# Diagonal blocks of a delta-rule inverse: row substitution in place of squaring, and state products with the state as the moving operand

### What does this kernel compute?

```python
decay = exp(where(causal, gc[..., :, None] - gc[..., None, :], -inf))
kb = kc * bc
a_mat = where(strict, einsum('nbhid,nbhjd->nbhij', kb, kc) * decay, 0.0) + eye(C)
u = triangular_solve(a_mat, vc * bc, lower=True, unit_diagonal=True)
w = triangular_solve(a_mat, kb * exp(gc)[..., None], lower=True, unit_diagonal=True)
qk = einsum('nbhid,nbhjd->nbhij', qc, kc) * decay

def step(s, inp):
    v_new = u_i - einsum('bhcd,bhde->bhce', w_i, s)
    o_i = (einsum('bhcd,bhde->bhce', q_i * exp(g_i)[..., None], s)
           + einsum('bhij,bhje->bhie', qk_i, v_new))
    s = (s * exp(g_last)[..., None]
         + einsum('bhcd,bhce->bhde', k_i * exp(g_last - g_i)[..., None], v_new))
```

### What was edited?

1. **Blocks of 16.** "ntr" and levels 1 to 3 are gone. VectorE folds each matrix of diagonal blocks to 128x16 (`compact`, a reduction over the 8 blocks, of which one is not zero in each row). For each row j of the blocks ScalarE picks that row (`pick`: `compact[:, :, j+1:]` scaled by `delta`, one where the row index in the block is j), one TensorE product with `bd16` ("sel") spreads it over the 16 rows of its block, for all 20 matrices at once, and VectorE multiplies it by column j of the solution and adds it to the columns behind j. `solved` is then unfolded to `XT`, and "xtr" turns XT to X for tiles 0 to 3.
2. **State products.** `stream_states` multiplies with 32 columns of keys or queries (16 and 16 zeros, spaced by GpSimd into `spaced`) as the stationary operand on one of four 32-column tiles of TensorE, and the state (128 columns) as the moving one. The result for keys comes out turned, and needs no further turn in ks 4; that for queries ("kst") is copied by ScalarE, and go 4 adds it by a product with the identity.
3. **Filler.** The counts ahead of the stages change. Ahead of the scan there are 96 steps before and after; in A 28 instead of 16, in B 28 instead of 40. In C the 16 memory steps now all stand ahead of ks of tile 2 (before: 9 until there, 7 behind).
4. The semaphores `vtok_mm` and `mkT_mm` become one, the memset of S moves, and GpSimd's level-4 masks wait for `compact_out` instead of `p_mm`.

```diff
-ROUNDS += [("kk", TT - 1)] + [("ntr", _t) for _t in range(TT)]
-for _l in range(1, 7):
-    for _x in ("p", "pt", "x", "xt") if _l < 4 else ("y", "x", "xt"):
-        ROUNDS += [(_x, level_count(_x, _l, _t)) for _t in range(TT if _l < 4 else TT - 1)
-                   if (_x, _l) not in (("pt", 3), ("x", 6))]
+ROUNDS += [("kk", TT - 1)] + [("sel", _j) for _j in range(BLK - 1)] + [("xtr", _t) for _t in range(TT - 1)]
+for _l in (4, 5, 6):
+    for _x in ("y", "x", "xt") if _l < 6 else ("y", "xt"):
+        ROUNDS += [(_x, level_count(_l, _t)) for _t in range(TT - 1)]
...
-FILL_EACH = {"grow": 2, "brow": 1, "ks": 1, "vn": 1, "go": 1, "ds": 1}
-FILL_FIRST = {"gcol": {0: 4}, "qk": {0: 4}, "kk": {4: 1}, "ntr": {0: 2}, "p": {0: 3, 5: 2, 10: 2},
-              "x": {0: 1, 5: 1, 10: 1}, "pt": {n: 1 for n in (1, 2, 3, 4, 6, 7, 8, 9)},
-              "xt": {0: 2, 5: 2, 10: 2, 15: 1, 19: 1}, "y": {0: 5, 4: 5, 8: 2}, "ks": {0: 0}, "vn": {0: 0}}
+FILL_EACH = {"grow": 3, "brow": 2, "ks": 2, "vn": 2, "go": 1, "ds": 2}
+FILL_FIRST = {"gcol": {0: 4}, "qk": {0: 4}, "kk": {4: 3}, "sel": {0: 3, **{n: 1 for n in range(6, 15)}},
+              "xtr": {0: 4}, "y": {0: 4, 4: 5, 8: 3},
+              "ks": {0: 0}, "vn": {0: 0}}
...
+        def block_rows(n):
+            return arena[:, Q0 + 8 * TOK + 320 * n:Q0 + 8 * TOK + 320 * (n + 1)]
+
+        compact, solved = (block_rows(n).rearrange("p (m i) -> p m i", i=BLK) for n in range(2))
+        terms, delta = block_rows(2), block_rows(3)[:, 0:BLK]
+
+        def picked(j):
+            return block_rows(4 + j % 4)[:, 0:TT * H * (BLK - 1 - j)]
...
+        spaced = [arena[:, Q0 + 9 * TOK + 768 * i:Q0 + 9 * TOK + 768 * (i + 1)].rearrange("p (h g x) -> p h g x", h=H, g=4)
+                  for i in range(2)]
...
-            for t in range(TT):
-                fill_before("ntr", t)
-                pe.wait_ge(sem("nd_out"), 2 * t + 2)
-                per_head_transpose("ntr", t, lambda h: PWT[:, t, h, :])
...
-                    per_head("p", level_count("p", level, t), lambda h: PWT[:, t, h, :], lambda h: PW[:, t, h, :])
...
-                        per_head_transpose("pt", n, lambda h: PW[:, t, h, :])
-                for t in range(TT):
-                    update(level, t)
-                for t in range(TT):
-                    update_t(level, t)
+
+            for j in range(BLK - 1):
+                fill_before("sel", j)
+                pe.wait_ge(sem("picked"), j + 1)
+                pe.matmul(bank("sel", j)[:, 0:TT * H * (BLK - 1 - j)], const("bd16"), picked(j), start=True, stop=True
+                          ).then_inc(sem("sel_mm"), 1)
+            for t in range(TT - 1):
+                fill_before("xtr", t)
+                pe.wait_ge(sem("xt0_out"), t + 1)
+                per_head_transpose("xtr", t, lambda h: XT[:, t, h, :])
...
+                    if level == 4:
+                        pe.wait_ge(sem("xtr_out"), t + 1)
...
+            def stream_states(stage, n, rows):
+
+                pe.wait_ge(sem("s0_in"), 48)
+                pe.wait_ge(sem("spaced_out"), 2)
+                b = heads(bank(stage, n)[:, :])
+                for h in range(H):
+                    for e in range(2):
+                        for g in range(4):
+                            mm = pe.matmul(b[32 * g:32 * g + 32, h, :], rows[:, h, g, ST * e:ST * e + 32],
+                                           S0[:, h, 2 * g + e, :], start=e == 0, stop=e == 1,
+                                           tile_position=(0, 32 * g))
+                mm.then_inc(sem(f"{stage}_mm"), 1)
...
-                    pe.wait_ge(sem("kst_out"), 1)
-                    per_head_transpose("ks", n, lambda h: kst_sb[:, h, :])
+                    stream_states("ks", n, spaced[0])
...
+                    if t == 4:
+                        pe.wait_ge(sem("kst_out"), 1)
...
-                        pe.matmul(b[:, h, :], vn_streams[:, h, :], QKD[:, 4, h, :], start=True, stop=False,
-                                  skip_group_check=True)
-                        for j in range(NB):
-                            c = slice(NP + j * ST, NP + (j + 1) * ST)
-                            mm = pe.matmul(b[:, h, j * ST:(j + 1) * ST], S0[:, h, j, :], qkv3[:, h, c],
-                                           start=False, stop=j == NB - 1, skip_group_check=True)
+                        pe.matmul(b[:, h, :], kst_sb[:, h, :], ident, start=True, stop=False)
+                        mm = pe.matmul(b[:, h, :], vn_streams[:, h, :], QKD[:, 4, h, :], start=False, stop=True)
...
+
+            then_wait(dve.tensor_reduce(delta, ident.rearrange("p (b i) -> p i b", i=BLK), AX.X, ALU.add))
...
+                dve.wait_ge(sem("nd_out"), 2 * t + 2)
+                dve.tensor_reduce(compact[:, H * t:H * t + H], PWT[:, t].rearrange("p h (b i) -> p h i b", i=BLK), AX.X,
+                                  ALU.add).then_inc(sem("compact_out"), 1)
+            then_wait(dve.tensor_copy(solved, delta.unsqueeze(1).to_broadcast([P, TT * H, BLK])))
+            for j in range(BLK - 1):
+                n = BLK - 1 - j
+                rows = result("sel", j)[:, 0:TT * H * n].rearrange("p (m i) -> p m i", i=n)
+                term = terms[:, 0:TT * H * n].rearrange("p (m i) -> p m i", i=n)
+                dve.tensor_tensor(term, rows, solved[:, :, j:j + 1].to_broadcast([P, TT * H, n]), ALU.mult
+                                  ).then_inc(sem("sel_out"), 1)
+                dve.wait_ge(sem("sel_out"), j + 1)
+                then_wait(dve.tensor_tensor(solved[:, :, j + 1:], solved[:, :, j + 1:], term, ALU.add))
+            for t in range(TT):
+                dve.tensor_tensor(XT[:, t].rearrange("p h (b i) -> p h b i", i=BLK),
+                                  solved[:, H * t:H * t + H].unsqueeze(2).to_broadcast([P, H, NB, BLK]),
+                                  const("bd16").rearrange("p (b i) -> p b i", i=BLK).unsqueeze(1).to_broadcast([P, H, NB, BLK]),
+                                  ALU.mult).then_inc(sem("xt0_out"), 1)
+            then_wait(dve.memset(S, 0.0))
+            dve.sem_inc(sem("widened"), 1)
...
+            def pick(j):
+
+                if j >= 4:
+                    act.wait_ge(sem("sel_mm"), j - 3)
+                act.activation(picked(j).rearrange("p (m i) -> p m i", i=BLK - 1 - j), compact[:, :, j + 1:], ACT.Copy,
+                               scale=delta[:, j:j + 1]).then_inc(sem("picked"), 1)
+
+            read_fills("kk", TT - 1)
+            act.wait_ge(sem("compact_out"), TT)
+            for j in range(3):
+                pick(j)
+            for j in range(BLK - 1):
+                read_fills("sel", j)
+                if j + 3 < BLK - 1:
+                    pick(j + 3)
+            for t in range(TT - 1):
+                keep("xtr", t, X[:, t])
+            act.wait_ge(sem("xt0_out"), TT)
...
-                        pool.wait_ge(sem("p_mm"), level_count("p", 3, t) + 1)
+                        pool.wait_ge(sem("compact_out"), t + 1)
...
+            pool.wait_ge(sem("xt_mm"), level_count(6, TT - 2) + 1)
+            pool.wait_ge(sem("qe_out"), TT)
+            for i, first in enumerate((4, 0)):
+                pool.memset(spaced[i][:, :, :, ST:2 * ST], 0.0)
+                for h in range(H):
+                    x = spaced[i][:, h].rearrange("p g (e x) -> p g e x", e=3)[:, :, 0::2, :]
+                    last = pool.tensor_copy(x, qkv3[:, first + h, NP:TOK].rearrange("p (g e x) -> p g e x", g=4, e=2))
+                last.then_inc(sem("spaced_out"), 1)
```

118 lines of the change are left out of this document (36 added, 82 removed).

### Where does the old version spend its time?

One profiled execution on the slowest core, in us unless ns is written; L12 is line 12 of the kernel. 1 busy time (PEld: TensorE's weight loads), 2 busy tenths in 40 slices (PEclk: granted clock), 3 DMA queues, 4 the chain that ended last, 5 costly groups with the idle time before them and its releaser, 6 DMA issues.

```text
span 1289.2 us, 19036 instructions
## 1 busy us (share of the span) xinstructions
PE 1245.0 (97%) x7705; PEld 1093.1 (85%) x7705; DVE 594.8 (46%) x815; ACT 411.6 (32%) x754; POOL 132.6 (10%) x90
## 2 busy tenths in 40 slices
PE   8998998999999799998999999999999999999997
PEld 8996566788776588887999998899998998898876
DVE  2664855423355756554333334534332442333347
ACT  3444311221223466664222222233321231132120
POOL 3330003013004321121000000200000000000000
PEclk9998999999988899999999999999999999999999
DMA  6225201000521613322221234012322222222222
GB/s 225 68 81 54 49 33 34 18 1 1 184 57 46 233 42 107 107 90 99 74 77 70 73 92 137 1 51 80 108 83 71 75 72 82 66 82 82 82 82 82
DMA packets 54380, 101.54 MB, mean 79 GB/s; under 512 B 12208, under 2 KB 33200, under 8 KB 53680
## 3 DMA queue, kind: packets, MB, share of 16 engines
q1 hardware_dynamic: 54320, 100.68, 25.3%
HBM read 94.21 MB, written 7.38 MB: 79 GB/s over the span
## 4 chain that ended last, share of the span: by engine, by line
PE 92%; DVE 4%; ACT 2%; DMA 1%; issue 1%; POOL 0%; SPq 0%; DVEq 0%
PE psum L591 44%; PE psum L1029 21%; PE psum L672 6%; PE psum L691 6%; PE psum L651 2%; PE psum L673 2%; PE psum L697 1%; PE psum L933 1%; PE psum L861 1%; PE psum L715 1%; PE psum L951 1%; PE psum L1038 1%; PE psum L849 1%; PE psum L912 1%; PE psum L897 1%
## 5 line engine op out<-in xcount | busy, mean ns | idle before, releaser
L591 PE MATMUL psum<-x_high,w_high 128*128 128x320 f32 x768 | 178.5, 310 | 4.9 <-DVE w_low L1412 4.9
L591 PE MATMUL psum<-x_low,w_high 128*128 128x320 f32 x768 | 178.2, 310 | 0.0
L591 PE MATMUL psum<-x_high,w_low 128*128 128x320 f32 x768 | 177.9, 310 | 0.0
L1412 DVE TENSOR_TENSOR w_low<-raw,w_high 128x1024 fp32r<-128x1024 f32 (+1 forms) x80 | 107.7, 1346 | 134.7 <-ACT w_high L1832 133.5
L1832 ACT CAST w_high<-raw 128x1024 fp32r<-128x1024 f32 (+1 forms) x80 | 90.8, 1135 | 165.2 <-PE psum L1029 155.4
L591 PEld LDWEIGHTS psum<-x_high,w_high 128*128 128x128 f32 x768 | 129.5, 189 | 5.7 <-issue 3.9
L591 PEld LDWEIGHTS psum<-x_low,w_high 128*128 128x128 f32 x768 | 129.7, 189 | 0.0
L591 PEld LDWEIGHTS psum<-x_high,w_low 128*128 128x128 f32 x768 | 129.6, 189 | 0.0
L1029 PE MATMUL psum<-w_high,hid_high 128*128 128x512 f32 x280 | 109.7, 392 | 0.0
L1029 PE MATMUL psum<-w_high,hid_low 128*128 128x512 f32 x280 | 109.7, 392 | 0.0
L1029 PE MATMUL psum<-w_low,hid_high 128*128 128x512 f32 x280 | 109.6, 392 | 0.0
(11 more groups left out here) (310 smaller groups left out, 2314.4 us busy)
## 6 DMA issues: line engine op xcount, KB each, us to landing
raw<-w_tiles SPq DMA_DIRECT2D x72, 512.0 KB, 3.5
raw<-w_mix SPq DMA_DIRECT2D x16, 768.0 KB, 4.3
ring<-w_h SPq DMA_DIRECT2D x12, 512.0 KB, 3.5
ring<-w_piece SPq DMA_DIRECT2D x24, 256.0 KB, 2.8
work<-w_h SPq DMA_DIRECT2D x9, 512.0 KB, 3.5
work<-cmkT SPq DMA_DIRECT2D x8, 512.0 KB, 3.7
work<-cmv SPq DMA_DIRECT2D x8, 512.0 KB, 4.6
mem_w<-w_mem SPq DMA_DIRECT2D x11, 256.0 KB, 2.7
```

The source lines that it names most:

```text
L591: mm = pe.matmul(ps[b0 + half][:, 0:HALF], weights[weight][:, c], act[part][:, k, half * HALF:(half + 1) * HALF], start=start and k == 0 a ...
L1412: dve.tensor_tensor(w_low[slot][:, 0:width], raw[slot][:, 0:width], w_high[slot][:, 0:width], ALU.subtract).then_inc(sem("low_out"), 1)
```

### What were the times without the change?

| | us |
|---|---|
| median of 3 runs | 1291.66 (1290.34 to 1295.38) |
| the profiled execution, its own time | 1291.4 |
| its span | 1289.2 |
| TensorE busy in the span | 1245.0 (97%) |
| VectorE busy | 594.8 (46%) |
| ScalarE busy | 411.6 (32%) |
| GpSimd busy | 132.6 (10%) |
| chain that ended last: share of TensorE | 92% |
| mean granted TensorE clock | 0.982 of full speed |

### Faster or slower?

Faster: a run takes 2.3% less time than it did.

| | before | after |
|---|---|---|
| median | 1291.18 us (4 runs) | 1261.30 us (4 runs, 1260.69 to 1263.97) |
| the profiled execution, its own time | 1291.4 | 1263.97 |
| its span | 1289.2 | 1262.2 |
| TensorE busy in it | 1245.0 | 1200.7 |
| start and length of the scan in it | 335.4, 94.6 | 309.0, 92.8 |

The ratio is 0.9766, 95% interval 0.9741 to 0.9792; the medians differ by 29.9 us. Predicted were 1250.0, with 1241 to 1265 as the range. The direction and the range held; the gain is 11 us smaller than the forecast, and the time lies outside the band that had the chance of 0.62 (1243 to 1257), in the next one. The profiled execution happens to be the slowest of the four, so the sum of the prediction is compared with 1263.97: 14 us short.

The account below looks back on a forecast made before the run. TensorE, busy 97%, was taken to bound the kernel, with VectorE bounding the scan's tail. From 1291.4 us, 30.8 came off ahead of the scan (-34.1 + 3.3) and 10.7 in it: 1249.9, rounded 1250; range 1241 to 1265.

Parts of the forecast that it names:

- the reductions: Loop entry, VectorE: 0.69 us each as for contiguous reads, at most twice that; +3 us kept for the range.
- the weights: Early in the scan: the fourth tile of memory weights wanted sooner, up to 1.5 us of wait, in the range.
- rival 2: Scan: the four 32-column tiles don't run beside each other, +10 us, 1260; chance 0.17 together with some clock falls.
- The net zero of the twelve moved steps: Filler moved from the inverse to the decay and key products: paid in full there, saved in full, net zero.
- (a): Ahead of grow 3: a filler tile ends there and TensorE waits for ScalarE to empty the bank, +0.7 us.
- (b): Ahead of brow 4: TensorE waits for ScalarE's bank copy, which stands behind two exponentials, +2.4 us.
- (c): Entry into the loop: about 2.3 us of idle TensorE, where before 0.52 and 1.21 were lost, +0.5 us.
- (d): Bank waits in the loop and behind it: 0.5 and 0.75 us against three of 0.5 before, -0.3 us.
- rival 3: TensorE's clock falls behind new waits: some 2 us a fall, four make 1258; in full 1310, chance 0.04.
- The scan's walk: New scan order followed step by step: on 1 at 48.1 us, VectorE never free from there, end at 84.0.
- The term of -10.7: Scan: ends at 84.0 us instead of 94.7, half of TensorE's 20 us saving lost because VectorE is late next.
- Rival 4: Scan tail: VectorE loses nothing, no stall at brow 4, TensorE's 20 us count in full: 1240; chance 0.07.

Follow-up runs that it names:

- experiment 6: Changed kernel with its twelve moved filler steps back behind the last key product and six steps ahead of the first sel product: 1254.24 us.
- experiment 2: Changed kernel with one filler step instead of two ahead of ks, vn and ds in the scan: 1245.49 us.
- experiment 5: Changed kernel with six filler steps instead of three ahead of the first sel product: 1256.92 us; with the wait behind grow 4 filled as well: 1252.97.
- experiment 4: Changed kernel with GpSimd's decays behind ks 4 and six subtractions put off until the last state update: 1264.06 us; with only four put off: 1256.18.
- Experiments 1: Two halves against the kernel before: substitution and new filler counts with old state products, 1278.31 us; new state products with old squaring and filler counts, 1273.24.

### Why was the prediction right or wrong?

The direction and the range came out, the range in part by luck. It was built from the reductions, the weights, rival 2 and falls of the clock; the largest part of the miss, 8.9 us in the scan, comes mostly from something that was not among them.

**Work removed and added, right.** The way to the scan is 26.4 us shorter: of the 34.1 us of TensorE work net, sel products and turns included, 7.7 came back as idle or slow time, where 3.3 were forecast. The net zero of the twelve moved steps held (experiment 6). The 1.48 us waits of stage A stayed.

**New idle time, (a) and (b) right, (c) and (d) too small.** 0.93 and 2.31 us stand against 0.7 and 2.4. At the entry the terms that the prediction lists add up to 4.4 us, which against 3.25 of filler leave 1.2 and not the 2.3 it writes; 3.16 were measured. Two steps failed there. It counted one reduction behind the two masks of tile 4 and nothing for the other four; and it took the contiguous row of 0.69 us for each. At 0.93 from start to start, which is within the bounds given, four take 3.8 us, so VectorE and not GpSimd sets the entry, and the pick comes 2.4 us after the masks instead of 0.7. (d): the three waits for ScalarE's copies are 0.63, 0.80 and 1.07 us, 0.5 more than the three before (0.50, 0.50, 0.98), where 0.3 less were forecast.

**The loop, right on who bounds it, wrong by 2.2 us.** No sel product was released by VectorE. The step that failed is rival 3's price, put down as a chance of one to four falls and left out of the sum: behind the new wait of 3.16 us the clock fell once, 1.7 us (4.48 against the 2.80 us of experiment 2's execution). Where the wait is filled it was not seen again (experiment 5). The levels and the turns ran at full clock, so rival 3 in full did not come. With 0.6 in A, 0.9 at the entry and 0.8 in the waits of (d) this makes 4.0 of the 4.4 us; the remaining 0.4 were not taken apart.

**The state products, right.** 1.95 us for "kst", against 2.1 from the earlier trace rows; rival 2 is out. Nothing of go 4's slow stretch is left. The band that the time fell in (1257 to 1264) was given to rival 2 or some falls of the clock; falls there were, three, but most of the miss has another cause. The prediction's "I expect no fall of the clock in their place" held for their place only: two of the three falls came later in the scan, TensorE was busy 72.0 us there where 65 were forecast, and the mean clock of the scan was 0.90. The spacing copies and the memory weights cost nothing that a row shows.

**The scan's walk, right up to on 1, wrong behind it.** on 1 at 48.3 against 48.1. Behind it the prediction wrote "on 1 and on 4 take 2 x 4.9" and took the rest from rows of the kernel before. That is the step that failed. In the kernel before GpSimd's eight decays, 390.95 to 399.0, lay under VectorE's wait of 13.32 us; the change removes this wait, and the same decays then stand beside on 1, on 4 and ds 2. Their price, 1.3 and 1.6 us on the two on's and 1.3 on ds 2 (the two subtractions behind share the last two), and 2.3 more by the subtractions on on 2, was in the prediction's own row of 1.75 against 0.68 and was charged by name to the loop alone. And VectorE, "never free" in the walk, waited 2.34 us ahead of vn 3, 0.94 ahead of on 2 and 1.74 ahead of on 3, each behind a product of TensorE at half speed. Undisturbed by GpSimd, the scan takes 84.2 us (experiment 4), and that this is the walk's 84.0 is in part luck. The rows that the walk took held some 2 us of the same contention (1.42 us at 403.46 for 0.68, 2.42 at 417.01 for 1.22), so it did charge a part without naming it; and experiment 4 has 1.7 us that the walk had not, since VectorE waits longer ahead of vn 3 and on 2, behind a ks 3 at half speed (2.05 us). By the steps as written (57.9, 5.2, 21.3) the walk ends at 84.4. The Trainium skill, "SBUF — State Buffer", section "Who interferes with whom", says that a VectorE instruction with at most one SBUF input, outside the two-port modes, does not contend with GpSimd; the trace agrees, with 3.35 us for each reciprocal beside the decays and 0.69 for L1378, which reads one operand from PSUM, beside a copy of GpSimd.

**What the prediction did not ask.** It noted that all 16 memory steps now stand ahead of ks 2, and that on 1 comes later by this. It did not ask what the scan would be with the old counts. Experiments 1 and 2 answer: the new products are worth 16 to 18 us of scan, and the new counts give 14 to 17 back. The term of -10.7 was the sum of two large ones, and neither stood in the text.

**Rival 4** (no loss to VectorE in the tail) stays out for this kernel: VectorE bounds the tail. It becomes nearly true with the filler evened out, where TensorE is busy 67.0 of 76.2 us.

### What carries over to other kernels?

A stretch in which an engine waited long hides what its neighbours do to it: before taking an operation's time from there for a schedule without the wait, look which other engine was busy under the wait and whether it will now run beside the operation. Where work is taken from TensorE, place the filler anew by who is late in each part: here, ahead of a chain on VectorE each filler step was paid in full, and behind its start seven of them were free. And when an edit creates an idle stretch of 3 us on TensorE, charge, beside the stretch, the slower products that may follow it.

### What did the runs show of the hardware that was not expected?

- A reduction of 512 elements to 64 with a step of 16 takes 1.00 us (a row of five starts one each 0.93 us) where one of contiguous elements to 2 takes 0.69.
- Operations of VectorE on two SBUF operands of two elements, 0.16 us alone, took 1.46 to 1.50 us beside GpSimd's subtractions of 640 elements: the loss of 1.3 us is as large as the largest of the operations of 512 elements (2.02 for 0.68).
- Behind the same idle time of 3.15 or 3.16 us, with identical code ahead of it, four executions had TensorE at 1.2 GHz for most of the next 4 us (4.31 to 4.48 us for six products) and two at 2.4 GHz throughout (2.80 us); in the four kernels in which the wait was filled no profiled execution showed a fall at this place.
